# The order in which SyncE issues an expert's weights: gate and up behind the product that frees them, then the preceding down weight

### Which function is being tuned?

```python
y = jnp.einsum('tf,fd->td', jax.nn.silu(xt @ ws_gate) * (xt @ ws_up), ws_down)
for c in range(N_EXPERTS // EXPERT_CHUNK):
    sl = slice(c * EXPERT_CHUNK, (c + 1) * EXPERT_CHUNK)
    g = jnp.einsum('td,edf->tef', xt, w_gate[sl])
    u = jnp.einsum('td,edf->tef', xt, w_up[sl])
    hdn = jax.nn.silu(g) * u * combine[:, sl, None]
    y = y + jnp.einsum('tef,efd->td', hdn, w_down[sl])
```

### What was edited?

For each expert SyncE now waits for g_e_put of expert e and issues the gate and up weights of expert e + 4, and then waits for y_e_put of expert e - 1 and issues the down weight of expert e + 3. The first group of four is taken out of the hardware loop, and the last down weight is issued behind it.

```diff
-            with sp.Fori(0, E // 4 - 1) as i:
+            def load_next(i, u):
+
+                sp.wait_ge(S["g_e_put"], 4 * i + (u + 1))
+                load_in(4 * i + (4 + u), u, s_wgu[u])
+                if not isinstance(i, int) or u:
+                    sp.wait_ge(S["y_e_put"], 4 * i + u)
+                    load_down(4 * i + (3 + u), (u + 3) % 4, s_wdn[(u + 3) % 4])
+
+            for u in range(4):
+                load_next(0, u)
+            with sp.Fori(1, E // 4 - 1) as i:
                 for u in range(4):
-                    sp.wait_ge(S["g_e_put"], 4 * i + (u + 1))
-                    load_in(4 * i + (4 + u), u, s_wgu[u])
-                    sp.wait_ge(S["y_e_put"], 4 * i + (u + 1))
-                    load_down(4 * i + (4 + u), u, s_wdn[u])
+                    load_next(i, u)
+            sp.wait_ge(S["y_e_put"], E - 4)
+            load_down(E - 1, 3, s_wdn[3])
```

### Where does the old version spend its time?

How to read it: one execution, slowest core, us unless ns; L and a number is a source line. 1 busy time by engine, 2 the same in 40 slices (tenths; PEclk the granted TensorE clock), 3 DMA queues, 4 the chain that set the end, 5 groups by cost and what they waited for, 6 DMA issues and landing times.

```text
span 1403.1 us, 19522 instructions
## 1 busy us (share of the span) xinstructions
PE 1354.0 (97%) x6569; PEld 969.6 (69%) x6569; DVE 975.6 (70%) x1446; ACT 702.4 (50%) x1006; POOL 438.5 (31%) x359
## 2 busy tenths in 40 slices
PE   8999999999999999999999999999999999999991
PEld 6777877768888888874546666666666666666660
DVE  6989898977311113558547888887887878787874
ACT  5236465659222223010034676767676767666652
POOL 0003242325444442010021433344434343434430
PEclk9999999999999999999999999999999999999996
DMA  9044455343233334640088999999999999999974
GB/s 263 9 132 75 94 92 83 92 71 98 84 97 105 98 98 173 263 195 1 0 316 309 349 369 359 364 366 374 371 368 372 364 374 363 371 363 372 368 251 139
DMA packets 140917, 315.80 MB, mean 225 GB/s; under 512 B 18128, under 2 KB 99712, under 8 KB 115456
## 3 DMA queue, kind: packets, MB, share of 16 engines
q1 hardware_dynamic: 126528, 281.50, 57.8%
q0 software_dynamic: 14336, 33.59, 10.0%
HBM read 297.27 MB, written 34.54 MB: 236 GB/s over the span
## 4 chain that ended last, share of the span: by engine, by line
PE 71%; DMA 13%; DVE 8%; DVEq 2%; issue 2%; ACT 2%; SPq 1%; POOL 0%; POOLq 0%; ACTq 0%
PE bank L735 17%; PE bank L737 16%; PE bank L736 16%; DMA gate_up<-moe_w_up_in 11%; PE bank L1150 5%; PE bank L742 4%; PE bank L932 3%; DVE arena L1504 3%; DVEq L1501 2%; PE bank L1015 2%; DVE arena L1510 2%; PE bank L1035 1%; ACT gate_up_high L1215 1%; PE bank L946 1%; PE bank L940 1%
## 5 line engine op out<-in xcount | busy, mean ns | idle before, releaser
L1504 DVE TENSOR_TENSOR gate_up_low<-gate_up,gate_up_high 128x1024 fp32r<-128x1024 f32 x256 | 296.5, 1221 | 97.2 <-ACT gate_up_high L1215 97.2
L1215 ACT ACTIVATE gate_up_high<-gate_up 128x1024 fp32r<-128x1024 f32 x256 | 249.7, 1049 | 93.2 <-DMA gate_up<-moe_w_up_in 93.2
L1215 ACT ACTIVATE arena<-bank 96x512 f32<-96x512 f32 (+5 forms) x244 | 128.7, 553 | 229.6 <-PE bank L737 114.2
L684 POOL DMA_INDIRECT acc_dram<-arena x64 | 114.4, 1788 | 332.9 <-DMA acc_dram<-arena 299.6
L735 PE MATMUL bank<-gate_up_high,rows_high 128*96 128x512 f32 x512 | 206.1, 402 | 5.1 <-DVE rows_low L1504 4.9
L737 PE MATMUL bank<-gate_up_high,rows_low 128*96 128x512 f32 x512 | 202.6, 396 | 0.0
L736 PE MATMUL bank<-gate_up_low,rows_high 128*96 128x512 f32 x512 | 201.0, 393 | 0.0
L1504 DVE TENSOR_TENSOR arena<-arena 128x512 f32<-128x512 f32 (+10 forms) x288 | 184.3, 675 | 15.7 <-ACT arena L1215 3.0
L742 PEld LDWEIGHTS bank<-arena 96*128 96x128 f32 (+5 forms) x1001 | 127.1, 186 | 53.6 <-issue 35.0
L610 POOL TENSOR_TENSOR wb_low<-arena,wb_high 128x1024 fp32r<-128x1024 f32 (+1 forms) x38 | 100.3, 2644 | 145.2 <-ACT wb_high L1215 145.2
L742 PE MATMUL bank<-arena 96*128 96x96 f32 (+5 forms) x1001 | 127.7, 266 | 6.9 <-DMA arena<-x_in 6.8
(11 more groups left out here) (191 smaller groups left out, 2583.2 us busy)
## 6 DMA issues: line engine op xcount, KB each, us to landing
gate_up<-moe_w_gate_in SPq DMA_DIRECT2D x64, 1024.0 KB, 18.8
gate_up<-moe_w_up_in SPq DMA_DIRECT2D x64, 1024.0 KB, 21.3
down<-moe_w_down_in SPq DMA_DIRECT2D x64, 1024.0 KB, 16.1
arena<-w_in_in SPq DMA_DIRECT2D x40, 512.0 KB, 4.1
arena<-w_glu_in SPq DMA_DIRECT2D x16, 512.0 KB, 3.9
arena<-w_lru_out_in SPq DMA_DIRECT2D x8, 768.0 KB, 4.9
arena<-x_in SPq DMA_DIRECT2D x8, 512.0 KB, 5.0
wu<-w_in_in SPq DMA_DIRECT2D x8, 512.0 KB, 7.7
```

What stands on the lines that cost most here:

```text
L684: nc.gpsimd.indirect_dma_start(out=acc_dram, out_offset=bass.IndirectOffsetOnAxis(ap=idxcol[:, 4 + c:5 + c].bitcast(u32), axis=0), in_=yb[ ...
L1215: return nc.scalar.activation(out_, in_, func, **kw)
L1504: return V_.tensor_tensor(out_, a, b_, op)
```

### What were the times without the change?

| | |
|---|---|
| median of 3 runs | 1408.64 us (1407.01 to 1409.7) |
| the profiled execution | 1404.81 us, span 1403.1 us |
| mean granted clock of TensorE | 0.989 |
| TensorE busy | 1354.0 us (97%) |
| DMA traffic | 315.80 MB, mean 225 GB/s |
| issue to landing: gate, up, down weight | 18.8, 21.3, 16.1 us |

### Did it help?

The kernel now needs 0.55% less time.

| | before | after |
|---|---|---|
| median of 6 runs each | 1408.81 us (1407.01 to 1409.7) | 1400.15 us (1398.68 to 1402.69) |
| ratio of the runs | | 0.9945, 95% interval 0.9934 to 0.9956 |
| the profiled execution, span | 1404.81, 1403.1 us | 1399.5, 1397.7 us |
| ScalarE's waits for gate and up weights, whole span | 93.2 us | 32.9 us |
| issue to landing: gate, up, down | 18.8, 21.3, 16.1 us | 17.9, 21.4, 20.8 us |

The kernel became faster: by the ratio 0.0055 x 1408.8 = 7.7 us, with an interval of 6.2 to 9.3 us. The loop's 59 periods are 6.6 us shorter in the profiled pair. A period is the time from one down issue to the next.

What follows compares the result with a forecast made beforehand. TensorE and full DMA engines bound the loop at almost the same rate, with late weights capping the gain at 8.3 us. Terms 4.5 and 2.8, together 7.3, less some 2 for stalls: 1408.6 - 5.3 = 1403.3 us, range 1399.8 to 1408.0.

Steps and rivals of the forecast that it cites:

- What bounds the loop: Expert loop: TensorE needs 9.74 us per expert, the 59 periods take 9.88 each; late weights stall it about 8.3 us, the cap.
- The idle stretch at the start: 755 to 760 us, DMA engines 0.10 busy: issuing the next gate weights near 755.9 moves the stream up about 4.5 us.
- The order: Expert loop: each gate and up pair goes ahead of a 1 MiB down weight, worth 2.8 us for ScalarE's waits.
- With DMA full, an earlier issue gains nothing by itself.: Steady stretch of the loop, DMA share 1.02 at 369 GB/s: issuing loads earlier was given no gain of its own.
- What was taken off: Expert loop: some 2 us subtracted from the 7.3 us of gains for stalls that remain.
- The strongest rival: the chain of scatter-adds: GpSimd in the loop: chain cannot beat 9.88 us per expert, about 1407.5 us in all; chance 0.30 for within 0.2%.

### Why was the prediction right, and where it missed?

The main cause of the gain: gate and up weights, two of the three loads of each expert, are issued as soon as their buffers are free, so the weight stream starts filling the idle DMA engines 4.6 us earlier against TensorE's work and does not run dry behind that, and TensorE starves for weights from about the 53rd down issue of the loop and no longer from the 20th. 1408.81 us became 1400.15, ratio 0.9945 (0.9934 to 0.9956), 7.7 us by the ratio.

**What bounds the loop.** The prediction took TensorE's 9.74 us per expert as the floor, read the excess (582.99 us for 59 periods, one per expert, 8.3 us more than 59 x 9.74) as late weights, and capped the gain there. It held. With half of each down weight left out, the loop of the old kernel took 574.47 us at 9.74 us per expert, and the kernel 8.2 us less (ratio 0.9942, 0.9927 to 0.9956). The change left 576.36 us, 1.9 us over that floor.

**The idle stretch at the start.** The prediction said that DMA engines only 0.10 busy from 755 to 760 us would be put to work, for 4.5 us. They were 0.71 busy after. The issue did move by 4.56 us against TensorE's work. With one wait put back, so that only expert 5's gate and up weights were late again, the gain was 4.4 us and not 7.7: that stretch is worth 3.3 us, in a comparison of two ratios with about 0.0011 of uncertainty each, so by about 2.3 us more or less. The mechanism was right. The term was perhaps too large, but 4.5 us is not excluded. It pays only as part of a whole: with expert 5's gate and up weights early and all others as before, the kernel took 1407.57 us beside 1406.55 (ratio 1.0006, 0.9996 to 1.0015). The queue ran dry at the next expert, with a DMA share of 0.80 and 0.62 from 765 to 775 us where it had been 1.00 and 0.97.

**The order.** Gate and up ahead of a down weight of 1.05 MB at 369 GB/s was put at 2.8 us. With the new order alone and the old issue times, 1.5 us came off (0.3 to 2.8), and the profiled loop was only 0.3 us shorter (582.67 us against 582.99). So the 2.8 us lie at the very edge of what was measured, and the term was probably too large. In the old kernel a down weight lands 16.1 us behind its issue, and the gate and up weights issued 0.6 and 1.0 us behind it after 18.8 and 21.3 us (medians), so they land in the order of issue. The Trainium skill ("DMA: Bandwidth & Descriptors", section "Queues, rings and completion order") says that on each engine a queue's descriptors are consumed in ring order while the engine takes turns between queues; the order of these landings agrees with the first half. Why not all of the 2.8 us arrives is open.

**"With DMA full, an earlier issue gains nothing by itself."** This is the step that failed. With the idle stretch kept and all later loads early, 4.4 us came off, 2.9 more than by the order alone. It shows in what the DMA engines moved. Here are 185 us of each kernel, from 5 us before the end of expert 0's down product: before, with the new order alone, with the stretch kept, and after.

```profile
754.85:939.85 185.00, 185.00 (x838) 125.84 (x837) 156.15 (x208) 126.35 (x189) 66.78 (x72) 1.00 0.99 349
```

```profile
755.07:940.07 185.00, 185.00 (x838) 125.83 (x837) 158.32 (x209) 127.25 (x190) 65.02 (x72) 1.00 0.99 349
```

```profile
758.55:943.55 185.00, 185.00 (x838) 125.83 (x837) 157.61 (x208) 127.59 (x190) 74.72 (x72) 1.00 0.99 354
```

```profile
755.97:940.97 185.00, 185.00 (x838) 125.81 (x837) 159.05 (x210) 127.69 (x190) 77.82 (x72) 1.00 1.01 359
```

The last two columns are DMA share and GB/s. With the stretch kept, 5 GB/s more than with the order alone are 0.93 MB in 185 us, at 369 GB/s 2.5 us of the stream, at the same share of 0.99. The changed kernel moved another 0.93 MB, 2.5 us, which is what filling the idle stretch brought. Both agree with the 2.9 and 3.3 us of the runs within their uncertainty. So a DMA share near 1.0 behind the stretch did not mean that nothing more could be moved there.

**What was taken off.** For stalls that would remain, 2 us were taken off, which gave 5.3 us and 1403.3 us. But 7.3 us is already 1.0 below the cap of 8.3, so the forecast left 8.3 - 5.3 = 3.0 us of stalls. The profile after has 1.9 us over the floor, so too much was taken off. The runs give 3.3 us for the idle stretch, 1.5 for the order and 2.9 for the early issue behind the stretch. They add up to 7.7 by construction, as each is the difference of two measured gains, and the stalls that remain are already in them. That the forecast of 5.3 us came so near 7.7 is in part luck: a missing term of 2.9 us stood against two terms that were probably too large.

**The strongest rival: the chain of scatter-adds.** GpSimd issues each of these DMAs, which add an expert's results into the sums in DRAM, when its predecessor has landed, and spends 286.0 us waiting, so it might not have been able to follow below 9.88 us per expert. It can: after the change it kept 9.74 us for 52 periods, with landings of 8.9 us (9.0 before). Its own wait even grew to 298.9 us. What it cost appears as a new row, ScalarE waiting for it 3 times, 4.0 us in all; with half the down weights left out that row has 5.4 us, 4 times, and no period of the loop is longer than 9.75. A long wait on the engine that paces itself by landings was not a sign of a limit here.

**How far the lead reaches.** Before, a starved period was 9.95 - 9.74 = 0.21 us longer than TensorE's own. A loop shorter by 6.6 us is 6.6 / 0.21 = 31 periods of lead, and the first long period came 33 later. With the new order alone it came 6 later, and with the idle stretch kept 21 later (behind the 41st down issue); at 0.21 us each that is 1.3, 4.4 and, for the changed kernel, 6.9 us, beside measured gains of 1.5, 4.4 and 7.7 us. That agrees with a lead built in the first experts and then used up little by little. The last 7 periods of the changed kernel average 10.0 us, so with more experts TensorE would probably go on starving as before; no run has more.

### What carries over to other kernels?

When a load stream and a compute engine run at nearly the same rate, look for the stretches where the DMA engines are idle just before the queue fills: what they lose there returns as stalls hundreds of microseconds later. Issue each load as soon as its own buffer is free, in the order of need, for all loads and not only the first: one expert's loads moved ahead only moved the idle time here (1407.57 us beside 1406.55). The cap is measured cheaply by leaving out part of the traffic (here 8.2 us), and tells when nothing more is to be won this way.

### What did the hardware show that was not expected?

- A DMA share of 1.0 did not mean a full rate. From 780 to 800 us the engines counted as 1.01 busy at 341 GB/s before and 1.02 busy at 363 GB/s after; in stretches of 40 us and more at 1.02 the rate was 361 to 371 GB/s. In the 40 us behind the end of expert 0's down product the kernel with the new order alone moved 339 GB/s at a share of 0.97, and the one that also issued the later loads early, but kept the idle stretch, 360 GB/s at 0.99. Work queued ahead raised the rate by more than the share shows.
- The loop's first experts can run at a lower TensorE clock. In two of the profiled executions, with the idle stretch kept and with half of each down weight left out, the granted clock was 0.72 and 0.78 in 750 to 755 us. That is a mean of time at 1.2 and at 2.4 GHz: matmuls followed each other by 0.43 us for a while and by 0.23 before and behind. TensorE had been busy from 730 to 750 us and then idle for 1.12 to 1.13 us. In the other four the same pause was followed by the full clock, so what made the difference is not shown. From the product behind that pause to the end of expert 0's down product it took 11.38 and 11.33 us, against 9.78 us in the kernel before, so the lower clock cost 1.6 us. That end came at 763.55 and 763.72 us against 759.85 to 761.19 in the others; the rest of the delay was there before the clock fell. This is why loops and medians, not spans, are compared above.
